# Two stage buffers in place of three for the weights of a split-precision decoder layer

## The edit

The first phase's ring of stage buffers has two buffers in place of three; the ring of the second phase keeps four. The load of piece w therefore waits for the split of piece w-2, where it waited for that of piece w-3. Nothing else is edited.

```diff
-STAGES_1, STAGES_2 = 3, 4
+STAGES_1, STAGES_2 = 2, 4
```

## What the kernel has to compute

```python
hn = rms_norm(h, attn_norm_gain[layer])
proj = hn @ w_in[layer]                      # 1024 -> q, k, v of both groups
qa = apply_partial_rope(rms_norm(qa, q_norm_a[layer]), cos, sin)
...
kb = apply_partial_rope(rms_norm(kb, k_norm_b[layer]), cos, sin)
oa, _ = banded_attention(qa..., ka, va, WINDOW_A - 1, sinks_a...)
ob = dilated_attention(qb, kb, vb)
mix = jnp.concatenate([oa, ob], axis=-1)
h = h + mix @ w_out[layer]
hn = rms_norm(h, mlp_norm_gain[layer])
h = h + jnp.square(jax.nn.relu(hn @ w_up[layer])) @ w_down[layer]
```

## Baseline

| what | before |
|---|---|
| time, median of 3 runs (lowest to highest) | 527.58 us (527.24 to 529.04) |
| time of the profiled execution | 529.18 us |
| its span on the slowest core; all cores | 527.4 us; 522.3 to 527.4 us |
| TensorE busy | 496.4 us (94%) |
| VectorE, ScalarE, GpSimd busy | 308.8, 250.7, 130.6 us |
| projection product of 128x256 (L1049), mean | 284 ns |
| weigh (L750), 18 times | 32.2 us; 35.5 us idle before them, on the load |
| TensorE busy in 90 to 120 us, granted clock | 27.64 of 30 us, 1.00 |
| TensorE busy in 150 to 180 us, granted clock | 28.05 of 30 us, 1.00 |
| TensorE busy in 30 to 60 us, granted clock, DMA share | 23.47 of 30 us, 0.94, 0.65 |

### Its profile

How to read it: one execution, slowest core, us unless ns; L and a number is a source line. 1 busy time by engine, 2 the same in 40 slices (tenths; PEclk the granted TensorE clock), 3 DMA queues, 4 the chain that set the end, 5 groups by cost and what they waited for, 6 DMA issues and landing times. The chain is left out here.

```text
span 527.4 us, 9475 instructions; the slowest of 8 cores (522.3 to 527.4 us)
## 1 busy us (share of the span) xinstructions
PE 496.4 (94%) x3607; PEld 466.9 (89%) x3607; DVE 308.8 (59%) x608; ACT 250.7 (48%) x472; POOL 130.6 (25%) x260
## 2 busy tenths in 40 slices
PE   5868999989999899999999699999999999999996
PEld 4868998989999899989998598899989989989985
DVE  2486658586457673487765456445555555555553
ACT  3666844545336352356543244265455455455450
POOL 1212389580733624335506100000000000000000
PEclk8798999999999999999999889999999999999999
DMA  5575402121002110022220031086665665665622
GB/s 155 173 214 184 180 2 80 45 78 37 5 1 81 42 40 1 1 81 93 100 90 0 33 129 40 1 262 182 195 186 178 196 185 178 197 182 179 199 81 80
DMA packets 17468, 57.57 MB, mean 109 GB/s; under 512 B 2832, under 2 KB 2832, under 8 KB 17424
## 3 DMA queue, kind: packets, MB, share of 16 engines
q1 hardware_dynamic: 17424, 56.97, 34.2%
HBM read 55.92 MB, written 1.05 MB: 108 GB/s over the span
## 5 line engine op out<-in xcount | busy, mean ns | idle before, releaser
L1048 PE MATMUL proj_ps<-w_hi,xT_hi 128*128 128x256 f32 x456 | 134.3, 294 | 2.0 <-DVE w_lo L853 1.6
L1049 PE MATMUL proj_ps<-w_lo,xT_hi 128*128 128x256 f32 x456 | 129.7, 284 | 0.0
L1050 PE MATMUL proj_ps<-w_hi,xT_lo 128*128 128x256 f32 x456 | 129.6, 284 | 0.0
L1258 DVE TENSOR_TENSOR w_lo<-w_stage,w_hi 128x1024 fp32r<-128x1024 f32 x60 | 73.6, 1226 | 31.3 <-ACT w_hi L1235 31.3
L1048 PEld LDWEIGHTS proj_ps<-w_hi,xT_hi 128*128 128x128 f32 x456 | 88.1, 193 | 3.4 <-DVE w_lo L853 2.6
L1049 PEld LDWEIGHTS proj_ps<-w_lo,xT_hi 128*128 128x128 f32 x456 | 88.2, 193 | 0.2
L1050 PEld LDWEIGHTS proj_ps<-w_hi,xT_lo 128*128 128x128 f32 x456 | 87.9, 193 | 0.0
L1235 ACT ACTIVATE w_hi<-w_stage 128x1024 fp32r<-128x1024 f32 x60 | 63.1, 1051 | 30.0 <-PE s_ps L1307 29.5
L1156 PE MATMUL up_ps<-xT_hi,w_hi 128*128 128x256 f32 (+1 forms) x272 | 76.6, 282 | 0.5 <-PEq L342 0.3
L1158 PE MATMUL up_ps<-xT_hi,w_lo 128*128 128x256 f32 (+1 forms) x272 | 76.5, 281 | 0.0
L1157 PE MATMUL up_ps<-xT_lo,w_hi 128*128 128x256 f32 (+1 forms) x272 | 76.5, 281 | 0.0
(11 more groups left out here) (128 smaller groups left out, 928.2 us busy)
## 6 DMA issues: line engine op xcount, KB each, us to landing
w_stage<-w_up_in SPq DMA_DIRECT2D x32, 512.0 KB, 3.4
w_stage<-w_down_in SPq DMA_DIRECT2D x32, 512.0 KB, 4.4
w_stage<-w_in_in SPq DMA_DIRECT2D x16, 512.0 KB, 4.4
probs<-x_in SPq DMA_DIRECT2D x10, 512.0 KB, 7.7
w_stage<-w_out_in SPq DMA_DIRECT2D x8, 512.0 KB, 3.5
w_stage<-w_in_in SPq DMA_DIRECT2D x4, 256.0 KB, 5.4
own_rows<-x_in SPq DMA_DIRECT2D x2, 512.0 KB, 4.8
layer_out<-y SPq DMA_DIRECT2D x4, 256.0 KB, 2.2
```

Source lines behind the costliest of these rows:

```text
L1048: nc.tensor.matmul(out, xT_hi[:, t, k, :], hi[:, :, k, :], start=(k == 0), stop=False)
L1049: nc.tensor.matmul(out, xT_hi[:, t, k, :], lo[:, :, k, :], start=False, stop=False)
L1050: ins = nc.tensor.matmul(out, xT_lo[:, t, k, :], hi[:, :, k, :], start=False, stop=(k == KT - 1))
L1258: nc.vector.tensor_tensor(w_lo[:, slot, :], stage[:, k % STAGES_2, :], w_hi[:, slot, :].bitcast(F32), ALU.subtract).then_inc(w_lo_done, 1)
```

## A guess before measuring

TensorE, busy nearly all the time and in order, was taken to bound the first phase's units. 527.6 + 18.2 (two stops) + 3 (low clock) + 2 (start) = 551 us; predicted 550 us, range 542 to 556.

## Timing with the edit

The edit cost 3.8% of the run time.

The kernel takes 547.52 us (median of 4 runs, 546.83 to 551.64) where the kernel before took 528.23 us (4 runs, 527.24 to 529.04): a ratio of 1.0377, 95% interval 1.0327 to 1.0426, or 19.3 us more. The profiled execution took 547.41 us; its cores span 539.3 to 545.6 us (522.3 to 527.4 before).

The account below looks back on a forecast made before the run.

Parts of the forecast that it names:

- The main cause: First-phase units: loads of pieces 10 and 14 wait for splits in the next unit, delaying GpSimd's norms and TensorE; 18.2 us.
- Two stops, 9.1 us each net: Units 0 and 1, pieces 10 and 14: TensorE stands about 9.8 us, about 0.7 given back, net 9.1; together 18.2 us.
- a little more: Norm of key tiles 4 to 7: 5.3 us from the end of the weighs, slightly longer with its waits, ending near 112.9.
- Only two of four units: Unit 1 repeats unit 0's delay with piece 14; unit 2 does not, since its third weigh is no piece of w_in.
- The low clock: After each gap TensorE runs slowly for some us, a product taking 0.41 us against mean 0.28; 1.5 us each, 3 together.
- The start, 2 us more: Kernel start: load of piece 2 moves right ahead of loads of x, similarly pieces 4 and 5; some 2 us more.
- The other side: GpSimd's loads come in time and uncrowded x tiles at the start give about 2 us back: 525.5 us; chance faster 0.03.

## Afterwards

### Why the prediction was right

The forecast was 550 us (542 to 556), by a sum of 551: two stops of TensorE at 9.1 us net, 3 us for a low clock after them, and 2 us at the start, 23.2 us in all. 547.52 us was measured, against 528.23 before, 19.3 us more. The cause was right, one term was wrong.

**The main cause.** With two buffers the load of a weight piece waits for the split of the piece two places ahead. For pieces 10 and 14 that split stands in the next unit, since its own slot is read up to the end of the unit before. GpSimd reaches the gain multiply of that piece 10 us before the load can even be issued (in the next unit over 20 us), takes its steps in order, and stands there with a head norm behind it whose inputs are ready; TensorE, in order too, stands at the transposes of these heads. TensorE's wait for the rotated rows grew from 3.5 to 20.3 us. With only these two loads made late and three buffers kept, the time was 1.0383 of before (1.0341 to 1.0424), as with the change (1.0377, 1.0327 to 1.0426). With all the other loads made late and these two not, it was 0.9997 (0.9969 to 1.0026).

**Two stops, 9.1 us each net.** Forecast: a split that ends at 101.8 us, weights on chip at 105.5, the norm done at 112.9, TensorE waiting from 103.1. Measured: 101.2, 105.6, 113.0 and 102.8; stops of 10.3 and 9.5 us. The two loads landed 4.4 and 3.6 us after their issue, within the 3.5 to 4.4 forecast (the rows shown give only 4.4). From the end of the weighs to the end of the norm the rows of before show 5.5 us, not the 5.3 of the forecast, whose "a little more" covers it. The following norm, for which TensorE waited 1.5 us before, is no longer waited for, which gives back 1.5 a stop, not 0.7. Net 16.8 us of waits (20.3 less 3.5) where 18.2 were forecast. With one of the two loads late alone the time was 1.0168 of before (1.0126 to 1.0210), about half, so the stops add up.

**Only two of four units.** Right: the last unit but one has no third piece of the input projection, and the trace shows no third stop.

**The low clock.** Forecast 1.5 us a stop; measured 1.53 and 1.63 us. The granted clock was 1.00 (2.4 GHz) before the stop and 0.50 (1.2 GHz) for the first 3.3 us of work after it, with products 0.21 us apart in place of 0.12. The forecast had a row for how slow a product is (0.41 us where the mean is 0.28), but none for how long that lasts: that 1.5 fits so well is in part luck. The Trainium skill says in "TensorE: Matmul & The Clock Gate", Part 1, that the throttled state is the default and activity releases it. The trace agrees: 0.50 when work began again, 1.00 after 3.3 us of it. The Trainium skill's "TensorE: Matmul & The Clock Gate", Part 1, also puts the penalty of the ramp under 1% of a typical kernel's span. Here the two ramps, one after each stop, cost 3.2 of 545.6 us (0.6%).

**The start, 2 us more: the step that failed.** The step was that the loads of pieces 2, 4 and 5, moved right ahead of loads of x, would delay tiles that TensorE waits for. They moved: on core 3, piece 4 was issued at 30.29 us before and 32.41 after, piece 5 at 32.73 and 36.33. But behind the first tile of x, whose load is issued ahead of all these pieces, the one that TensorE waits long for is token tile 6, and its load is issued ahead of pieces 4 and 5. TensorE's transposes of that tile on core 3, in the kernel before and in the kernel after:

```profile
40.63 1.97 PE L1009 MATMUL t_ps<-ident,probs 128*128 128x128 f32 x8 [7.22 <-DMA probs<-x_in]
```

```profile
39.87 1.97 PE L1009 MATMUL t_ps<-ident,probs 128*128 128x128 f32 x8 [5.14 <-DMA probs<-x_in]
```

The next tile is transposed 6.8 us and 7.4 us later without a wait for its load in either kernel, so these two moved loads fell where there was room; behind piece 2, issued at 16.43 us in place of 6.97, a tile of x was waited for by 0.3 us. GpSimd's first head norm began on core 3 at 60.09 us before and 59.99 after: 0 us, not 2. One core alone would be weak evidence, since the cores of one execution differ by some 4 us here; but the mean of the eight was 58.6 us before and 58.3 after. That all the other loads late cost nothing (0.9997) says the same. I had taken the share of DMA time at the start for a queue in which every moved load delays TensorE, and not asked which load ends a wait; no row gave the 2 us.

**What was not foreseen.** TensorE's short waits for split weights fell from 1.8 to 0.7 us on core 3. The terms then close on core 3: 16.8 for the stops and 3.2 for the clock, less 1.1 for these waits and 0.1 at the start, make 18.8 us; the core spans 18.9 us more (545.6 against 526.7). The forecast was too high by 1.4 us on the stops, 2.1 at the start and 1.1 here, and too low by 0.2 on the clock.

**The other side**, that the loads come in time and the start gains 2 us (525.5 us): its condition held in the run with all other loads late, where no weigh with a norm right behind it waited for a load; the time was 0.9997 of before (0.9969 to 1.0026), so no such gain was measured either.

### What to carry to other kernels

Before a ring of buffers is cut, write for each load what its issue then waits for, and look for the first wait on that load on each in-order engine: what stands behind that wait is late as well, however idle the engine is. Two of thirty loads alone brought the whole cost (1.0383 of the time before, where the change took 1.0377); with their two consumers moved behind the next norms, the same two buffers took 0.9994 of the time before (0.9968 to 1.0020), with 512 KB less of buffer. The Trainium skill's "DMA: Bandwidth & Descriptors", Rules for kernel authors, advises to issue a transfer early and to wait on its semaphore late. This case agrees (1.0377 with the two waits ahead of the norms, 0.9994 with them behind), and shows that here, where the issue couldn't come earlier, moving the wait was enough.
